# A hybrid decoder layer with 32 experts: w2 in 16 KB runs, w1's columns read in pieces of four, new front and tail

## The edit

1. w2 is loaded so that a partition holds four rows that follow each other in memory, a run of 16 KB, where it held four rows that lie 128 rows apart, runs of 4 KB. The hidden units must then lie on the partitions in the same order. For that `up` takes w1's columns in pieces of four, alternate pieces to the lower and the upper PSUM partitions, and `turn` takes every fourth column. b1 is brought into the same order.
2. The front transposes raw x, forms the row of root factors with a matmul, and multiplies by it and by norm1 on the way out of PSUM. x comes on two queues. The order of the projections starts with k and v; q's weights come in whole units, and q is projected with 64 columns for each half of the PSUM partitions.
3. w_o comes in two halves. The sample tokens (tile 2) are routed first, then tiles 0 and 1, in pieces between the matmuls of the output projection.
4. The last expert's w2 comes by halves of its output columns. `down`, the copies, `combine`, the adds and the stores are done for the first half, then for the second.

```diff
-W_UNITS = [C_K, C_QB, C_KB, C_VB, C_VB + UNIT] + [C_RB + UNIT * i for i in range(2)] \
+W_UNITS = [C_K, C_Q, C_Q + UNIT, C_QB, C_KB, C_VB, C_VB + UNIT] + [C_RB + UNIT * i for i in range(2)] \
     + [C_GA + UNIT * i for i in range(4)] + [C_GB + UNIT * i for i in range(4)]
-NU = 2 + len(W_UNITS)
+NU = len(W_UNITS)
...
-TILE_ORDER = [("q", j) for j in range(4)] + [("k", 0)] + [("va", t) for t in range(3)] \
+PLACE_ORDER = [18, 0, 2, 12, 6, 4, 14, 16, 8, 10]
+PLACES = len(PLACE_ORDER)
+
+
+TILE_ORDER = [("k", 0)] + [("va", t) for t in range(3)] + [("q", j) for j in range(4)] \
...
-        w2v = w2.rearrange("l e (j f p) c -> (l e) j p f c", f=4, p=P)
-        w2r = w2.rearrange("l e (j f p) c -> (l e) j p f c", f=2, p=P)
+        w2v = w2.rearrange("l e (i p k) c -> (l e) i p (k c)", i=2, p=P)
+        w2r = w2.rearrange("l e (i p a b) c -> (l e) i a p (b c)", i=2, a=2, b=2, p=P)
+        w2_end = w2[0, EXPERTS - 1].rearrange("(i p k) (c m) -> c i p k m", i=2, p=P, m=512)
...
+                elif e < EXPERTS - 1:
+                    sp.dma_start(room, w2v[e, k]).then_inc(chunk_in[i % PLACES], 16)
                 else:
-                    sp.dma_start(room.rearrange("p (f c) -> p f c", f=4), w2v[e, k]).then_inc(chunk_in[i % PLACES], 16)
+                    load_end(m, k)
+
+            def load_end(m, c):
+                for i in range(2):
+                    sp.dma_start(ring[:, m + i, :].rearrange("p (k c) -> p k c", k=4), w2_end[c, i]
+                                 ).then_inc(w2_last[2 * c + i], 16)
...
-            pe.transpose(ps[:, NB, 0:8], norm1_row[:, :], ident[0:8, 0:8]).then_inc(n_ready, 1)
-
+            pe.transpose(ps[:, NB, T:T + 8], norm1_row[:, :], ident[0:8, 0:8]).then_inc(n_ready, 1)
+
+
+            for t, (t0, r) in enumerate(TILES):
...
+                for k in (0, 1, 2, 4, 5, 6, 7, 3):
+                    if k == 3 and t == 0:
+                        pe.wait_ge(n_freed, use(N_USES, "n1_column"))
+                    pe.transpose(ps[:, k, t0:t0 + r], acc[0:r, t, P * k:P * k + P], ident[0:r, 0:r])
             for t, (_, r) in enumerate(TILES):
-                pe.wait_ge(xn_ready, t + 1)
-                for half in range(2):
-                    u = 2 * t + half
-                    if u >= 4:
-                        pe.wait_ge(xnT_ready, u - 3)
-                    for k in range(4):
-                        mm = pe.transpose(ps[:, XB + u % 4, P * k:P * k + r],
-                                          xn[0:r, t, P * (4 * half + k):P * (4 * half + k) + P], ident[0:r, 0:r])
-                    mm.then_inc(xT_ready, 1)
-
-            pe.wait_ge(xnT_ready, 6)
+                pe.wait_ge(rstd_ready, t + 1)
+                pe.matmul(ps[:, 7 - t, T:T + r], small[0:r, 8 + t:9 + t].broadcast_to([r, P]), ident[0:r, 0:r],
+                          start=True, stop=True, skip_group_check=True).then_inc(row_psum, 1)
...
+                if kind == "q":
+                    for m in (1, 2):
+                        need_unit(m)
+                    for k in range(KD):
+                        for g in range(KVH):
+                            mm = pe.matmul(ps[HD * g:HD * g + HD, bank, 0:T], unit(1 + g)[:, k, HD * j:HD * j + HD],
+                                           xnT[:, k, :], start=(k == 0), stop=(k == KD - 1))
+                    mm.then_inc(pj_ready, 1)
+                    return
...
                     for q in range(4):
-                        o = 64 * (q % 2)
-                        mm = pe.matmul(ps[o:o + 64, q // 2, :], xeT[:, k, SLOTS * which:SLOTS * (which + 1)],
-                                       ring[:, slot, 512 * q:512 * q + 512], start=(k == 0), stop=(k == KD - 1))
+                        o, i = 64 * (q % 2), q // 2
+                        columns = ring[:, slot, 1024 * i:1024 * i + 1024].rearrange("p (j a x) -> p a j x", a=2, x=4)
+                        mm = pe.matmul(ps[o:o + 64, i, :].rearrange("p (j x) -> p j x", x=4),
+                                       xeT[:, k, SLOTS * which:SLOTS * (which + 1)], columns[:, q % 2],
+                                       start=(k == 0), stop=(k == KD - 1))
                     mm.then_inc(w1_used, 1)
...
-                            mm = pe.transpose(ps[:, 2 + gl, o:o + P], u_sb[:, q, 256 * r + gl:256 * r + gl + 255:2], ident)
+                            mm = pe.transpose(ps[:, 2 + gl, o:o + P], u_sb[:, q, 2 * r + gl:2 * r + gl + 509:4], ident)
                 mm.then_inc(ut_done, 1)
+
+            def down_end(c, part, loads=None):
+
+                main, j = loads is None, 2 * c + part
+                slot = PLACE_ORDER[CHUNK_AT["w2", EXPERTS - 1, c] % PLACES] + part if main else j
+                pe.wait_ge(w2_last[j], 16 if main else 16 * loads + 16)
+                for f in range(4 * part, 4 * part + 4):
+                    for a in range(2):
+                        at = 512 * (f % 4) + 256 * a
+                        mm = pe.matmul(ps[64 * a:64 * a + 64, 7 - c, 0:256], hT[:, 1, order_of(f), :],
+                                       ring[:, slot, at:at + 256], start=(f == 0), stop=(f == KF - 1), skip_group_check=True)
+                mm.then_inc(w2_used, 1)
+
+            def combine_end(p, c):
+                for t, (t0, r) in enumerate(TILES):
+                    out = ps[:, (0, XB)[c] + t, :] if t < 2 else ps[64 * c:64 * c + 64, 2 + c, :]
+                    pe.matmul(out, gpickT[:, t0:t0 + r], y_sb[:, 512 * c:512 * c + 512], start=True, stop=True
+                              ).then_inc(comb_done if c else half_done, 1)
...
+                down_end(0, 0, b)
+                down_end(0, 1, b)
+                pe.wait_ge(y_copied, 2 * p + 1)
+                down_end(1, 0, b)
+                down_end(1, 1, b)
+                pe.wait_ge(y_half_copied, 1 if main else b + 1)
+                combine_end(p, 0)
                 pe.wait_ge(y_copied, 2 * p + 2)
-                combine(3 * p + 3, 0, XB)
-                combine(3 * p + 4, 1, 0)
-                combine(3 * p + 5, 2, 2)
+                combine_end(p, 1)
...
+            dve.wait_ge(row_copied, 3)
+            for k in range(KD):
+                dve.scalar_tensor_tensor(xnT[:, k, :], ps[:, k, 0:T], cols[:, k:k + 1], rstd_row, ALU.mult, ALU.mult
+                                         ).then_inc(xnT_ready, 1)
...
+            def tail(p, c0):
+                for c in range(2):
+                    for t in range(3):
+                        if c:
+                            dve.wait_ge(comb_done, 3 * p + t + 1)
+                        else:
+                            dve.wait_ge(half_done, c0 + t + 1)
+                        if t < 2:
+                            into, bank = acc[:, t, 512 * c:512 * c + 512], ps[:, (0, XB)[c] + t, :]
+                        else:
+                            into, bank = acc[64 * c:64 * c + 64, 2, 0:512], ps[64 * c:64 * c + 64, 2 + c, :]
+                        dve.tensor_tensor(into, into, bank, ALU.add).then_inc(comb_added if c else half_added, 1)
```

More of the change, by code:

```diff
@@ L28 @@
 TILES = [(0, 128), (128, 128), (256, 64)]
+ROUTED = (2, 0, 1)
 HEADS, KVH, HD = 8, 2, 64
@@ L306, in layer @@
         y_copied, comb_done, comb_added = (sem(n) for n in ("y_copied", "comb_done", "comb_added"))
+        y_half_copied, half_done, half_added = (sem(n) for n in ("y_half_copied", "half_done", "half_added"))
         def slot_of(m):
@@ L337, in _ @@
         def _(sp):
[L338 to L348, removed]
+            sp.dma_start(acc[:, 0, :], x_tile(0)).then_inc(x_in[0], 16)
+            sp.dma_start(cst[:, 0:2 * P], consts[:, 0:2 * P]).then_inc(ident_in, 16)
+            sp.wait_ge(x_in[1], 16)
             def load_unit(m):
-                c = W_UNITS[m - 2]
+                c = W_UNITS[m]
                 sp.dma_start(unit(m), w_in[0, :, c:c + UNIT].rearrange("(k p) c -> p k c", p=P)
-                             ).then_inc(unit_in[m], 16)
-            for m in range(2, STREAM_SLOTS):
+                             ).then_inc(unit_in[m % STREAM_SLOTS], 16)
+            for m in range(STREAM_SLOTS):
                 load_unit(m)
-                if m == 2:
+                if m == 3:
                     sp.dma_start(cst[:, 2 * P:NCONST], consts[:, 2 * P:NCONST]).then_inc(consts_in, 16)
@@ L405, in _ @@
                 load_chunk(i)
-            sp.wait_ge(h_psum, 3)
-            for i in range(8, PLACES):
-                load_chunk(i)
+            sp.wait_ge(h_psum, 2)
+            load_chunk(8)
+            sp.wait_ge(h_psum, 4)
+            load_chunk(9)
             for i in range(PLACES, len(CHUNKS)):
@@ L432, in last_loads, with store_half @@
                 next_w2(base + EXPERTS - 2, EXPERTS - 2)
[L433 to L437, removed]
+                sp.wait_ge(w1_used, (base + EXPERTS - 1) * KD + 4)
+                for c in range(2):
+                    load_end(2 * c, c)
+            def store_half(t, half):
                 if t < 2:
```

(220 more changed lines are left out.)

240 lines of the change are left out of this document (105 added, 135 removed).

## What the kernel has to compute

```
u = rmsnorm(x, norm1) @ w_in          # T = 256 prompt + 64 sample tokens, D = 1024
# u is split into q, k, v of windowed attention, q, k, v and gates of a gated linear attention,
# and per-channel gates; both branches are merged: merged
h = x + merged @ w_o
x2 = rmsnorm(h, norm2)
logits = x2 @ w_router + b_router     # 32 experts
top_v, top_e = top_k(logits, 4); gate = softmax(top_v)
def expert_mlp(x, w1, b1, w2, b2):    # w1 1024 x 2048, w2 1024 x 1024, float32
    u = x @ w1 + b1
    x_glu = minimum(u[..., ::2], 7.0)
    x_lin = clip(u[..., 1::2], -7.0, 7.0)
    return (x_glu * sigmoid(1.702 * x_glu) * (x_lin + 1.0)) @ w2 + b2
y = h + sum over the 4 chosen experts of gate * expert_mlp(x2)
```

## Where the time went without the edit

| what | us |
|---|---|
| time, median of 3 runs (1237.56 to 1240.15) | 1237.74 |
| profiled execution, its own time | 1237.37 |
| its span in the profile | 1235.5 |
| TensorE busy in the span (95%) | 1173.9 |
| up-projection matmuls (L996), busy | 450.5 |
| down-projection matmuls (L1033), busy | 229.2 |
| VectorE busy / ScalarE busy | 327.5 / 186.4 |

### Profiler output for the unedited kernel

The page is one execution under the profiler, slowest core; times in us unless marked ns, Lnnn a source line. Parts: engine busy times, 40 slices in busy tenths (PEclk is TensorE's granted clock), DMA queues, the critical chain, the costliest instruction groups (busy, mean ns, idle before and its releaser), DMA issues.

```text
span 1235.5 us, 12516 instructions
## 1 busy us (share of the span) xinstructions
PE 1173.9 (95%) x5353; PEld 527.4 (43%) x5353; DVE 327.5 (27%) x656; ACT 186.4 (15%) x335; POOL 25.3 (2%) x50
## 2 busy tenths in 40 slices
PE   5999999999999999999999999999999999898997
PEld 4776678744343433334343333333333333232332
DVE  3405423614222322212222322212121212121222
ACT  2115321102111110101111110101010101010111
POOL 4101000000000000000000000000000000000000
PEclk9999999999999999999999999999999999999999
DMA  9734151974999999999999999999999999999995
GB/s 263 243 103 139 35 136 48 405 309 150 420 415 422 421 422 422 421 422 420 422 421 423 421 422 420 423 421 421 418 423 420 422 419 421 421 421 421 422 420 206
DMA packets 82218, 439.92 MB, mean 356 GB/s; under 512 B 12814, under 2 KB 28528, under 8 KB 65728
## 3 DMA queue, kind: packets, MB, share of 16 engines
q1 hardware_dynamic: 80336, 434.99, 87.2%
q0 software_dynamic: 1808, 4.10, 1.1%
q10 hardware_dynamic: 16, 0.00, 0.0%
HBM read 436.38 MB, written 3.67 MB: 356 GB/s over the span
## 4 chain that ended last, share of the span: by engine, by line
PE 68%; DMA 27%; ACT 2%; DVE 1%; issue 1%; SPq 0%; DVEq 0%; ACTq 0%
DMA ring<-in_w 27%; PE ps L996 24%; PE ps L1033 10%; PE ps L604 10%; PE ps L897 5%; PE ps L1050 3%; PE ps L806 3%; PE ps L831 2%; PE ps L1010 2%; PE ps L899 1%; PE ps L582 1%; PE ps L976 1%; ACT hnT L1373 1%; PE ps L723 1%; PE ps L836 1%
## 5 line engine op out<-in xcount | busy, mean ns | idle before, releaser
L996 PE MATMUL ps<-ring,hnT 128*64 128x512 f32 x2048 | 450.5, 594 | 17.8 <-DMA ring<-in_w 17.0
L996 PEld LDWEIGHTS ps<-ring,hnT 128*64 128x64 f32 x2048 | 148.8, 137 | 305.0 <-issue 267.8
L1033 PE MATMUL ps<-ring,xnT 128*64 128x512 f32 x1024 | 229.2, 594 | 12.4 <-DMA ring<-in_w 10.9
L1033 PEld LDWEIGHTS ps<-ring,xnT 128*64 128x64 f32 x1024 | 74.2, 137 | 161.6 <-issue 136.0
L1810 DVE TENSOR_TENSOR xnT<-ps,b1T 128x512 f32<-128x512 f32 x32 | 22.1, 692 | 436.1 <-PE ps L1010 436.1
L604 PE MATMUL ps<-xnT,ring 128*128 128x320 f32 x464 | 132.6, 442 | 0.8 <-DVE xnT L1448 0.8
L1350 ACT COPY hnT<-ps 128x1024 f32<-128x1024 f32 x32 | 32.4, 1013 | 483.5 <-PE ps L996 483.5
L1831 DVE TENSOR_TENSOR acc<-acc,ps 128x1024 f32<-128x1024 f32 x34 | 41.4, 1218 | 240.4 <-PE ps L1050 240.4
L604 PEld LDWEIGHTS ps<-xnT,ring 128*128 128x128 f32 x464 | 87.9, 193 | 39.1 <-issue 3.9
L1050 PE MATMUL ps<-xnT,cst 128*128 128x512 f32 (+3 forms) x204 | 84.0, 617 | 4.4 <-ACT xnT L1363 2.8
L897 PE MATMUL ps<-region,cst 128*128 128x512 f32 x128 | 59.6, 606 | 0.0
(11 more groups left out here) (264 smaller groups left out, 667.6 us busy)
## 6 DMA issues: line engine op xcount, KB each, us to landing
ring<-in_w SPq DMA_DIRECT2D x192, 2048.0 KB, 27.9
ring<-in_w_in SPq DMA_DIRECT2D x15, 1024.0 KB, 5.7
ring<-in_w_o SPq DMA_DIRECT2D x1, 4096.0 KB, 15.9
acc<-in_x_prompt SPq DMA_DIRECT2D x4, 512.0 KB, 9.2
ring<-in_w_in SPq DMA_DIRECT2D x8, 256.0 KB, 5.5
ring<-in_w_a SPq DMA_DIRECT2D x2, 1024.0 KB, 9.7
ring<-in_w_b SPq DMA_DIRECT2D x1, 2048.0 KB, 14.9
out<-ring POOLq DMA_DIRECT2D x1, 1024.0 KB, 8.1
```

The source lines that it names most:

```text
L996: mm = pe.matmul(ps[o:o + 64, q // 2, :], xeT[:, k, SLOTS * which:SLOTS * (which + 1)], ring[:, slot, 512 * q:512 * q + 512], start=(k == ...
L1033: mm = pe.matmul(ps[64 * c:64 * c + 64, 6, :], hT[:, which, order_of(f), :], ring[:, slot, D * (f % 2) + 512 * c:D * (f % 2) + 512 * c + 512],
```

## Timing with the edit

The edit saved 1.3% of the run time.

| what | before | after |
|---|---|---|
| median of the runs, us | 1237.65 (1236.9 to 1240.15) | 1222.06 (1217.04 to 1224.62) |
| profiled execution, its own time | 1237.37 | 1223.35 |
| span | 1235.5 | 1221.2 |

The ratio is 0.9866, 95% interval 0.983 to 0.9901: 16.6 us less, with 12 to 21 us inside the interval. The gains of this document go by such ratios; the two medians lie 15.6 us apart. Forecast were 28 us less, 1209 us; 1222.06 lies in the upper part of the range given, 1199 to 1227.

What follows compares the result with a forecast made beforehand. The prediction took the experts' weight transfers as the bound, TensorE close behind. Stream -17 us, front 4, routing perhaps 2 and tail 5 made -28 us in all: 1209 us, range 1199 to 1227.

Steps and rivals of the forecast that it cites:

- The reading of the alternating rate: Expert weight transfers: slow stretches, 10 us at 404 GB/s, are w2 in 4 KB runs; fast ones, 18 at 431, w1.
- the transfers set the pace from the first expert on: From about 303 us: 402.7 MB of w1 and w2 set the pace, the queue never empties, TensorE is close behind.
- The stream: w2 of some 30 experts, 126 MB, at 430 instead of 406 GB/s: 310 us become 293, -17 us.
- the 27.9 us of waits: TensorE's waits for expert weights, 17.0 + 10.9 us, taken as the cap on what faster transfers can return.
- The up-projection's columns in pieces of four: Up-projection: alternate pieces of four columns should cost nothing, with the same columns and the same pairs of matmuls.
- the way in which the kernel was said to become slower: Up-projection, 450.5 us busy, slowed a fifth by 16-byte pieces of w1: 90 us more, about 1290 us; slower 0.10.
- The front's 4 us: Before the experts: first projection at about 13 instead of 17.13 us; TensorE stays busy, so 4 us reach the end.
- Routing: Routing before the first expert: the new order takes perhaps 2 us from its waits.
- The tail: After the last transfer: a quarter of the down-projection, half the combining and smaller stores remain; -6 us, 5 counted.

## Afterwards

### Why the prediction was right, and where its sum was too large

**The main cause.** The gain is the run length of w2. With only w2's runs changed from 4 to 16 KB (and the order of columns and biases that it requires), and front, routing and tail left as they were, the kernel took 1224.01 us instead of 1237.02, a gain of 14.3 us by the ratio, beside 16.6 for the whole change. The experts' weights, 402.7 MB, set the time, and their rate rose from 421 to 428 GB/s. The repeated unit of the stream is a pair of experts, and each begins with these matmuls, first in the kernel before, then in the changed one, then with w2 in runs of 8 KB:

```profile
677.76 1.18 PE L899 MATMUL ps<-region,cst 64*128 64x512 f32 x4
...
915.81 1.18 PE L899 MATMUL ps<-region,cst 64*128 64x512 f32 x4
...
1155.90 1.18 PE L899 MATMUL ps<-region,cst 64*128 64x512 f32 x4
```
```profile
732.76 1.18 PE L928 MATMUL ps<-region,cst 64*128 64x512 f32 x4
...
906.98 1.18 PE L928 MATMUL ps<-region,cst 64*128 64x512 f32 x4
...
1143.42 1.18 PE L928 MATMUL ps<-region,cst 64*128 64x512 f32 x4
```
```profile
912.86 1.18 PE L899 MATMUL ps<-region,cst 64*128 64x512 f32 x4
...
1150.53 1.18 PE L899 MATMUL ps<-region,cst 64*128 64x512 f32 x4
```

Four pairs late in the stream went from 60.02 us each ((1155.90 - 915.81) / 4) to 59.11 ((1143.42 - 906.98) / 4). Four are taken because some pairs are up to 1.6 us longer than the others, and the long ones come back after four: 58.73, 58.73, 60.25, 58.73 in the changed kernel. With w2 in runs of 8 KB the kernel took 1230.34 us, and a pair 59.42. From the start of the first expert to the down-projection of expert 30, which leaves front and tail out, it took 905.5 us before, 906.1 with everything changed but w2's runs, 897.7 with w2 in 8 KB runs, 893.6 with w2 in 16 KB runs alone, and 893.2 in the changed kernel: the time follows the runs of w2, whatever front and tail are.

**The reading of the alternating rate was right.** 404 GB/s for 10 us and 431 for 18 us was read as w2 in short and w1 in long runs; with w2 in long runs the same stretches show 426 and 430. A packet's cost follows as an estimate: w2 of a pair comes in 2048 packets of 4 KB or 512 of 16 KB, that is 96 fewer on each of 16 DMA engines, and 0.91 us / 96 is 9.5 ns. For the 8 KB runs it is 0.60 us / 64 = 9.4 ns. So here the gain goes by the number of packets, at the same cost for each.

**That the transfers set the pace from the first expert on was right for the end, and not yet for TensorE.** Up to 678 us before, and 733 us after, each pair takes 55.23 us, TensorE's own pace: a pair's 25.2 MB in that time would be 456 GB/s, but only 421 to 428 arrive, so TensorE uses up the ring's reserve, an estimate from these rates. Only then does it wait, and the rate of the transfers decides when it ends.

**The stream was forecast at -17 us and gave 12.2 in the profile; w2's runs changed alone gave 14.3 by the measured times.** This term was too large in two places. The rate of 430 GB/s was that of w1's best stretch; the mean came to 428, and a pair became 0.91 us shorter where 1.1 had been forecast. And the last pair does not count: TensorE waits for weights up to 1151 us before, and up to 1129 us after, and then runs that pair at its own pace, 52.6 us from its start to the down-projection of expert 30 in both kernels. The last expert's w2, which now comes in 2 KB runs at 383 to 400 GB/s (1190 to 1200 us), costs nothing for the same reason: TensorE does not wait for it. Nor were the 27.9 us of waits the most that faster transfers could return, as the prediction took them to be. The eight pairs from 677.76 to 1155.90 us took 478.1 us, and at 55.23 us each they would have taken 441.8: 36.3 us were lost to the transfers before. After, it is 24.0 us (seven pairs from 732.76 to 1143.42 us), where the waits show 19.4.

**The up-projection's columns in pieces of four cost nothing, as forecast:** 450.5 us and 594 ns before, 449.3 us and 594 ns after. That was also the way in which the kernel was said to become slower. The Trainium skill's page "SBUF — State Buffer", section "Specifications (TRN2)", speaks of lines of 16 bytes and asks for at least two accesses to each line for full bandwidth. A piece of four float32 values is as long as one line; the trace agrees.

**The front's 4 us were there and did not reach the end.** The first projection starts at 13.36 instead of 17.13 us, 3.8 us earlier. But its first eight matmuls take 7.10 us, while eight such matmuls at full clock take 4.47 us. By this duration TensorE ran part of them at half clock, 1.2 GHz. The record of the granted clock still reads 1.00 there in the changed kernel's trace; in the trace of the kernel with everything changed but w2's runs it shows the loss, 0.78 and 0.88 between 10 and 20 us, and there the first eight matmuls took 6.26 us:

```profile
10.00:15.00 5.00, 3.75 (x12) 2.43 (x12) 4.50 (x11) 0.00 (x0) 0.00 (x0) 0.78 1.10 353
15.00:20.00 5.00, 5.00 (x27) 3.88 (x25) 0.00 (x0) 0.75 (x2) 1.80 (x4) 0.88 1.10 348
```

The Trainium skill's page "TensorE: Matmul & The Clock Gate", section "What's actually happening", says that the throttled clock is the default and that activity releases it; the trace agrees. All three kernels with the new front show this loss, 1.8 to 2.6 us. Of the three with the front of before two ran their first 16 matmuls in 8.88 us, and one in 10.65. What in the new front brings it on is not shown. The step that failed is "TensorE is busy from there to the first expert, so the 4 us reach the end": busy is not at full clock. At 206 us the lead is 4.3 us (L604 at 206.54 before, L628 at 202.25), because the kernel before had lost some to half clock itself, between 45 and 55 us and between 165 and 175 us. Then the changed kernel has its own episode:

```profile
205.00:210.00 5.00, 5.00 (x37) 4.48 (x35) 0.99 (x1) 0.44 (x1) 1.85 (x2) 0.97 0.57 166
210.00:215.00 5.00, 5.00 (x17) 4.13 (x18) 0.64 (x1) 2.45 (x4) 0.00 (x0) 0.50 1.03 353
215.00:220.00 5.00, 5.00 (x17) 3.45 (x16) 2.38 (x4) 0.53 (x1) 0.00 (x0) 0.85 1.05 394
```

The granted clock (third number from the end) of 0.50 between 210 and 215 us, with its neighbours, is 3.4 us lost: the matmuls with w_a that took 4.55 us before take 6.62. One microsecond of lead is left at the output projection (253.34 to 252.38). With everything changed but w2's runs, the first expert started at 300.30 us, 2.7 us earlier than before, and the kernel took 1233.68 us instead of 1237.02, ratio 0.9962, 4.7 us less. The changed kernel with the old tail took 1220.74 us where w2's runs alone took 1224.01, though the intervals of the two overlap. So front and routing are worth perhaps 3 us of the 6 that were forecast. One trace cannot settle it: the first expert starts at 301.32, 303.03 and 305.43 us in the three traces with the front of before, and at 300.30, 302.79 and 303.23 us in the three with the new one, 1.2 us earlier in the mean.

**Routing was forecast at -2 us and gave +0.7.** From the first matmul with w_o to the first expert it took 49.7 us before and takes 50.4. The long chain from the last addition to h to the first expert's tokens was not shortened: 303.03 - 292.59 = 10.4 us before, 302.79 - 292.00 = 10.8 after, since half of tile 1 now runs through it in place of the sample tile.

**The tail was forecast at -5 us and gave 1.8 in the profile, nothing that the runs can show.** With the old tail put back into the changed kernel it took 1220.74 us, against 1222.06, and its trace is 1.7 us longer in the tail. Two steps failed. First, "only a quarter of that work, one half of the combining ... remain behind the last transfer": in TensorE's order the combining of the first half stands behind the last part of the down-projection, so both halves, 5.90 us, remain, 1.2 us more than before. Second, it was assumed that the last transfer ends the kernel. It did not even in the kernel before, whose last down-projection takes 7.38 us where one that waits for nothing takes 7.09: 0.3 us was all that the last transfer cost there. In the changed kernel the last down-projection runs its 7.08 us without a wait for its weights; TensorE's own chain ends last, and it had as much work as before. What was saved are two gaps of 1.3 and 1.5 us around the last down-projection, in which TensorE waited for ScalarE's copies. With w2 in 4 KB runs and the new tail the transfer does arrive last, but it comes in runs of 2 KB, at 348 to 390 GB/s, with two waits of 0.43 and 0.53 us, and the stretch from expert 30's down-projection to the end was 26.6 us against 27.0.

**So the time was met by its largest term and a wide range.** The mechanism of w2's runs held and made most of the gain; of the 11 us that front, routing and tail were to add, the profile shows 2.0.

### What to carry to other kernels

Where one queue streams weights at a full DMA share, cut windows as short as one tensor's transfer: two rates that alternate at the same share show which tensor has short runs, and what lengthening them is worth. Bring data into long runs by permuting the contraction on the compute side; a moving operand read in 16-byte pieces cost nothing here. Measure the period of a repeated unit, over as many units as its pattern has, rather than adding up waits. A gain at the front or the tail has to be followed to the end: count what the engine still has to do in its own program order behind the last transfer, look whether it waits for that transfer at all, and follow the granted clock where it starts earlier.

### What the runs showed of the hardware

- Run length still matters between 4 and 16 KB: 404 to 409 GB/s for stretches of w2 in 4 KB runs, 426 to 430 in 16 KB runs. With w2 in 4, 8 and 16 KB runs the mean over 300 us is 421, 425 and 428 GB/s, and a pair of experts takes 60.02, 59.42 and 59.11 us. Both steps give about 9.5 ns for each packet that a DMA engine is spared, an estimate from these times.
- The profile's waits understate what a slow stream costs. They fell by 8.5 us, the stretch became 12.2 us shorter. A pair of 60.02 us beside one of 55.23 has 4.8 us of waiting; over the eight pairs that were limited by the transfers it is 36.3 us, where the waits show 27.9.
- Stretches of half clock come and go in the attention part, up to 3.4 us lost in each. The changed kernel, the one with the old tail and the one with all but w2's runs had one between 205 and 220 us; of the three kernels with the front of before, one had two (165 to 175 and 213 to 222 us), one had two of half the size (45 to 55 and 165 to 175 us), one had none. In the four that fell after 205 us, the fall shows first in the same group of matmuls with 16 moving columns, whose 1.91 us became 2.69 to 3.31; in the other two kernels they ran in 1.91 us. What decides it stays open. Such a stretch is about half as large as the spread of the changed kernel's runs, 1217.04 to 1224.62 us.
